# Hand-placed function tables on ScalarE, and experts' weights in 16 KB rows, in a two-layer hybrid backbone

**Profile.** How to read it: one execution, slowest core, us unless ns; L and a number is a source line. 1 busy time by engine, 2 the same in 40 slices (tenths; PEclk the granted TensorE clock), 3 DMA queues, 4 the chain that set the end, 5 groups by cost and what they waited for, 6 DMA issues and landing times. The chain is left out here.

```text
span 2943.6 us, 33357 instructions
## 1 busy us (share of the span) xinstructions
PE 2546.3 (87%) x12301; PEld 1503.2 (51%) x12302; DVE 656.6 (22%) x1566; ACT 591.7 (20%) x1232; POOL 219.9 (7%) x363
## 2 busy tenths in 40 slices
PE   7988989899999996977898959888999997877775
PEld 3554455554444444544544536646668884444443
DVE  1333251551010013000000033433341112000002
ACT  3232200552000002111111122320351011111111
POOL 5000000000000000111121200000000001111111
PEclk9988999999999997999999979899999997999997
DMA  7201102113555432999989532211213466999991
GB/s 255 72 29 50 43 1 71 22 37 125 197 193 193 171 143 118 397 419 420 403 344 391 215 113 75 64 49 38 58 44 115 150 246 254 419 418 414 411 398 49
DMA packets 186392, 561.04 MB, mean 191 GB/s; under 512 B 24058, under 2 KB 129080, under 8 KB 133824
## 3 DMA queue, kind: packets, MB, share of 16 engines
q1 hardware_dynamic: 170816, 536.04, 47.6%
q0 software_dynamic: 14656, 20.68, 2.1%
q10 hardware_dynamic: 832, 3.15, 0.3%
HBM read 562.40 MB, written 22.02 MB: 199 GB/s over the span
## 5 line engine op out<-in xcount | busy, mean ns | idle before, releaser
L1869 PE MATMUL banks<-arena,Y 128*64 128x256 f32 x4352 | 498.7, 385 | 103.0 <-DMA arena<-in_moe_w_gate_dram 55.4
L1869 PEld LDWEIGHTS banks<-arena,Y 128*64 128x64 f32 x4352 | 326.7, 139 | 297.6 <-issue 106.9
L564 PE MATMUL banks<-hT,arena 128*128 128x512 f32 (+1 forms) x1216 | 448.4, 525 | 26.1 <-ACTq L358 12.9
L564 PEld LDWEIGHTS banks<-hT,arena 128*128 128x128 f32 x1216 | 233.9, 194 | 226.9 <-issue 202.1
L1459 PE MATMUL banks<-hT,arena 128*128 128x512 f32 (+1 forms) x1024 | 337.0, 487 | 0.4 <-ACTq L358 0.4
L1459 PEld LDWEIGHTS banks<-hT,arena 128*128 128x128 f32 x1024 | 193.2, 190 | 140.9 <-issue 127.7
L1884 PE MATMUL banks<-arena,scr 128*64 128x512 f32 x1088 | 256.0, 613 | 6.1 <-ACT scr L1903 5.8
L1459 PE MATMUL banks<-Y,arena 128*128 128x512 f32 (+1 forms) x512 | 170.3, 486 | 0.0
L1884 PEld LDWEIGHTS banks<-arena,scr 128*64 128x64 f32 x1088 | 79.3, 140 | 135.7 <-issue 118.6
L1914 DVE TENSOR_TENSOR scr<-scr,banks 128x256 f32<-128x256 f32 x68 | 28.6, 421 | 530.8 <-PE banks L1869 530.8
L1459 PEld LDWEIGHTS banks<-Y,arena 128*128 128x128 f32 x512 | 97.3, 190 | 67.8 <-issue 61.2
(11 more groups left out here) (350 smaller groups left out, 2418.3 us busy)
## 6 DMA issues: line engine op xcount, KB each, us to landing
arena<-in_moe_w_gate_dram SPq DMA_DIRECT2D x59, 2048.0 KB, 15.1
arena<-in_moe_w_up_dram SPq DMA_DIRECT2D x59, 2048.0 KB, 15.2
arena<-in_moe_w_down_dram SPq DMA_DIRECT2D x59, 2048.0 KB, 15.1
arena<-in_w_in_dram SPq DMA_DIRECT2D x76, 1024.0 KB, 5.2
arena<-in_w_ada_dram SPq DMA_DIRECT2D x48, 1024.0 KB, 6.3
arena<-in_w_branch_dram SPq DMA_DIRECT2D x32, 512.0 KB, 3.4
arena<-in_w_out_dram SPq DMA_DIRECT2D x8, 1024.0 KB, 4.9
arena<-moe_outputs POOLq DMA_DIRECT2D x6, 1024.0 KB, 7.1
```

What stands on the lines that cost most here:

```text
L564: last = pe.matmul(bank[:, t["t0"]:], w, hT[:, k, t["t0"]:], start=(k == 0), stop=(k == KT - 1))
L1869: last = pe.matmul(ps[2 + j][BLK * q:BLK * q + BLK, 0:256], x, third(h, j)[:, 512 * k + 256 * q:512 * k + 256 * q + 256], start=(k == 0), ...
```

**Starting point.**

- median of 3 runs: 2949.99 us (2942.12 to 2952.26)
- the profiled execution, its own time: 2945.44 us
- its span: 2943.6 us
- PE busy: 2546.3 us (87%)
- DVE, ACT, POOL busy: 656.6, 591.7, 219.9 us
- mean granted clock of TensorE: 0.954
- moved by DMA: 561.04 MB, mean 191 GB/s

**Task.**

```python
D_MODEL, EXPERT_HIDDEN, MOE_EXPERTS, DEPTH, SEQ, CTX_LEN = 1024, 512, 32, 2, 256, 256

def rmsnorm(x, g):
    xf = x.astype(jnp.float32)
    y = xf * lax.rsqrt(jnp.mean(xf * xf, axis=-1, keepdims=True) + EPS)
    return y.astype(x.dtype) * g

def hier_moe(h, w_group, b_group, w_router, b_router, w_gate, w_up, w_down):
    ...
    def expert_block(args):
        xblk, e = args
        return (jax.nn.silu(xblk @ w_gate[e]) * (xblk @ w_up[e])) @ w_down[e]
    ...
    y_s = yb[dest] * gate_s[:, None].astype(h.dtype)
    return jnp.zeros_like(h).at[tok_s].add(y_s)
```

**Patch.** ScalarE's tables are now loaded by explicit instructions in the program. One set, which holds exponential, logarithm and the plain functions, serves Exp and Ln; Silu, Sigmoid and Sin each have their own. The loads stand at the beginning of the stretch that uses a set.

The gate, up and down matrices of an expert are laid down so that a partition holds one contiguous piece of 16 KB of each instead of two pieces of 8 KB. For gate and up that puts features 8p to 8p+7 on partition p. The token rows are written to DRAM in an order of features that fits this, by the ScalarE copies out of PSUM, in runs of four features. For down, partition p holds hidden units 4p to 4p+3, so the gate and up matmuls take their 256 moving columns as runs of two out of every four; they were contiguous before.

```diff
--- before.py
+++ after.py
@@ -379,9 +379,20 @@
                     last = pe.transpose(ps[g % 4][:, P * i:P * i + P], src(g, i), ident)
                 last.then_inc(sig("turned"), 1)
 
-        def scalar_turn(act, book, dst, g0=0, alone=False):
+        def scalar_turn_halved(act, book, g0):
+
+
+            b = book.base("turned", 8 - g0) - g0
+            book.base("turned_out", 4 - g0 // 2)
+            for g in range(g0, 8):
+                act.wait_ge(sig("turned"), b + g + 1)
+                dst = rowsY[:, g // 2, :].rearrange("p (x f c) -> p f x c", x=2, c=4)[:, 64 * (g % 2):64 * (g % 2) + 64, :, :]
+                act.activation(dst, ps[g % 4][:, :].rearrange("p (f x c) -> p f x c", x=2, c=4), ACT.Copy)\
+                   .then_inc(sig("odd_turned_out" if g % 2 else "even_turned_out"), 1)
+
+        def scalar_turn(act, book, dst, g0=0):
             b, h = book.base("turned", 8 - g0) - g0, book.base("turned_out", 4 - g0 // 2) - g0 // 2
-            for g in range(g0, 8, 1 if alone else 2):
+            for g in range(g0, 8, 2):
                 act.wait_ge(sig("turned"), b + g + 1)
                 act.activation(dst(g), ps[g % 4][:, :].rearrange("p (i t) -> p i t", i=4), ACT.Copy)\
                    .then_inc(sig("odd_turned_out" if g % 2 else "even_turned_out"), 1)
@@ -404,7 +415,18 @@
 
 
 
+        EXP, SILU, SIGMOID, SIN = "natural_log_exp_and_others", "silu_and_others", "sigmoid_and_others", "trig_and_small"
+        functions_loaded = [None]
+
+        def functions(act, name):
+
+
+            if functions_loaded[0] != name:
+                act.preload_act_table_set(name)
+                functions_loaded[0] = name
+
         def scalar_rms(act, book, L, which, t0=0, before=None):
+            functions(act, EXP)
             b = book.base("square", KT)
             for k in range(KT):
                 if which == 1:
@@ -573,6 +595,8 @@
         def scalar_project(act, L, phase, between=()):
 
             between = iter(between)
+            if phase == "ml":
+                functions(act, SILU)
             conv = [t for t in tiles if t["L"] == L and t["phase"] == phase and t["kind"] == "conv"]
 
             def turned_on(t):
@@ -581,12 +605,15 @@
                 if c:
                     act.wait_ge(sig("projection_by_vector"), c[0]["convs"])
                     qk = c[0]["out"][:, c[0]["t0"]:]
+                    functions(act, SILU)
                     act.activation(qk, qk, ACT.Silu).then_inc(sig("mlstm_qk"), 1)
 
             for t in tiles:
                 if t["L"] != L or t["phase"] != phase:
                     continue
                 q = t["q"]
+                if t["kind"] == "sigmoid":
+                    functions(act, SIGMOID)
                 act.wait_ge(sig("projected"), q + 1)
                 if t["kind"] == "conv":
                     cw, cb, n = t["extra"]
@@ -1296,9 +1325,11 @@
 
         def scalar_filters(act, L, book):
             for i in range(2):
+                functions(act, SIN)
                 act.wait_ge(sig("filter_angle"), 2 * L + i + 1)
                 act.activation(HA(i), HA(i), ACT.Sin).then_inc(sig("filter_sine"), 1)
                 yield
+            functions(act, EXP)
             for n in range(2):
                 act.wait_ge(sig("filter_windowed"), 2 * L + n + 1)
                 if n == 1:
@@ -1809,11 +1841,13 @@
             return sig(f"{name}_layer{L}")
 
 
+
+
         def rows_of_expert(ap):
-            return ap.rearrange("o (q p c) n -> p (o q) (c n)", q=2, p=P)
-
-        def halves(ap):
-            return ap.rearrange("p (q m) -> p q m", q=2)
+            return ap.rearrange("o (p c) n -> p (o c n)", p=P)
+
+        def hidden_half(w, k, q):
+            return w[:, 512 * k:512 * k + 512].rearrange("p (m x c) -> p m x c", x=2, c=2)[:, :, q, :]
 
         def sync_experts_ahead(sp, L):
             if L == 0:
@@ -1824,7 +1858,7 @@
                 for j, name in enumerate(names):
                     if x == 1:
                         sp.wait_ge(lk(f"{name}_loaded", L), 16)
-                    sp.dma_start(halves(third(x, j)), rows_of_expert(a["moe_" + name][L][x:x + 1, :, :]))\
+                    sp.dma_start(third(x, j), rows_of_expert(a["moe_" + name][L][x:x + 1, :, :]))\
                       .then_inc(lk(f"{name}_loaded", L), 16)
 
         def sync_moe(sp, L):
@@ -1844,7 +1878,7 @@
                         sp.wait_ge(lk("down", L), first + 1)
                     sp.sem_inc(sig("sync_steps"), 1)
                     src = a["moe_" + name][L][bass.ds(e, 1), :, :]
-                    sp.dma_start(halves(third_at(buf, j)), rows_of_expert(src)).then_inc(lk(f"{name}_loaded", L), 16)
+                    sp.dma_start(third_at(buf, j), rows_of_expert(src)).then_inc(lk(f"{name}_loaded", L), 16)
 
         def tensor_moe(pe, L):
             n = pairs(pe, L)
@@ -1867,7 +1901,7 @@
                             x = xe(h)[:, P * (k % 4) + BLK * (k // 4):P * (k % 4) + BLK * (k // 4) + BLK]
                             for q in range(2):
                                 last = pe.matmul(ps[2 + j][BLK * q:BLK * q + BLK, 0:256], x,
-                                                 third(h, j)[:, 512 * k + 256 * q:512 * k + 256 * q + 256],
+                                                 hidden_half(third(h, j), k, q),
                                                  start=(k == 0), stop=(k == KT - 1))
                         last.then_inc(lk("gate_up", L), 1)
                     pe.wait_ge(lk("hidden", L), b + 1)
@@ -2195,11 +2231,12 @@
             for L in range(DEPTH):
                 t0 = lo(L)
                 scalar_rms(act, book, L, 0, 0, first_modulation if L == 0 else None)
-                scalar_project(act, L, "ml", chain(idle(8), scalar_gates(act, L)))
+                scalar_project(act, L, "ml", chain(idle(10), scalar_gates(act, L)))
                 scalar_gate_columns(act, L)
                 meet(act, me, book)
                 scalar_mlstm(act, L, book)
                 meet(act, me, book)
+                functions(act, SIN)
                 scalar_project(act, L, "hy", chain(idle(2), scalar_filters(act, L, book)))
                 meet(act, me, book)
                 scalar_hyena(act, L, book)
@@ -2218,7 +2255,7 @@
                 scalar_merge(act, L, book)
                 meet(act, me, book)
                 scalar_rms(act, book, L, 1, t0)
-                scalar_turn(act, book, rows_dst(rowsY), 2 * (t0 // P), alone=True)
+                scalar_turn_halved(act, book, 2 * (t0 // P))
                 act.drain()
                 z = t0 // P
                 act.dma_start(hrows[L].rearrange("(t p h) n -> p t (h n)", p=P, h=2), rowsY[:, z:, :])\
```

**Effect.** The kernel now needs 1.6% more time.

The changed kernel takes 2992.57 us (median of 4 runs, 2985.83 to 2999.93), against 2947.11 us before (4 runs). The ratio is 1.0155, with a 95% interval of 1.0123 to 1.0186: the change makes the kernel slower by about 1.5%.

The account below looks back on a forecast made before the run. The prediction took weight transfers to bound the experts' stages and TensorE the rest, except waits for short ScalarE chains. From 2950 us it took 13 for tables and 7 for larger pieces, giving 2930 us, range 2902 to 2952.

Parts of the forecast that it names:

- Step 1: Experts' stages, about 900 us together: bound by weight transfers, with gate and up matmuls idling 103.0 us, mostly for weights.
- Step 2: Experts' weight transfers, some 880 us: 16 KB pieces halve the packets, gaining 0 to 2%, taken as 7 us.
- Step 3: Experts' loop: gathers wait behind larger packets, 0.5 us for each of 68 blocks, about 2965 us; any slower ending 0.13.
- Step 4: Gate and up matmuls: moving columns in runs of two cost almost nothing; 103.0 us of idle would hide a tenth more.
- The fear that gate and up would take 1.5 times as long: Gate and up matmuls: strided moving columns exceed the idle by 146 us, about 3080 us; any slower ending 0.13.
- Step 5: ScalarE table loads in RMS norms and mLSTM ends: loading saves 13 us; those in the experts' loop cost nothing.
- my sum: ScalarE table savings in the RMS norms and mLSTM ends, added as 4 + 4 + 5 = 13 us.

**Why the prediction was wrong.**

The prediction was 2930 us: 13 us less than before for the tables and 7 us less for the larger pieces of weights. The changed kernel took 2992.57 us, against 2947.11 before. It was slower because each block of the experts' loop waits for two landings of GpSimd's transfers in a row, and the larger pieces of weights make every landing longer.

**The main cause.** GpSimd's loop over the blocks gathers the token rows of a coming block and scatters the outputs of a finished one, and ahead of each it copies a column of indices and drains. That drain lasts until GpSimd's previous gather or scatter has landed: it ends less than 0.1 us behind that landing in the median, and over 90% of the gathers and scatters start less than 1 us behind it. One block therefore costs two landings in a row. With weights in 8 KB pieces a landing takes 6.6 us in the median (6.8 in the middle of the stage), so two of them and 0.8 us each make 15.2 us, about the 15.0 us that the 6.29 MB of an expert's three matrices take at 420 GB/s (an estimate from the rate that the profile shows while weights stream): the two chains were even. With 16 KB pieces a gather lands in 8.1 and a scatter in 7.6 us, and two with their 0.8 us each make 17.3 us. The gather comes late, TensorE waits for it (125.0 us, where it waited 12.5 us before), and gives the weights' buffers back later. The experts' stages grew by 61.4 us, 0.9 us for each of 68 blocks. That each half of this is needed was measured: with one drain a block instead of two the changed kernel took 2905.7 us, though its landings still took 8.0 and 8.2 us; and with nothing but the 8 KB pieces put back (the experts then compute something else, with the same amount of work) the landings were at 6.6 us again and the kernel took 2924.4 us.

That the size of the weights' pieces alone lengthens the landings is shown. How it does so is a reading: gathers and scatters share the 16 transfer engines with the weights, a packet of 8 KB held an engine for a median of 311 ns and one of 16 KB for 611 ns, and a small packet that takes turns with them would wait longer. No view here shows a packet in its queue. The Trainium skill ("DMA: Bandwidth & Descriptors", Queues, rings and completion order) says that an engine serves the queues that have work in turn and changes over only between packets. By that rule the landings would grow with the weights' packets, and the runs agree: 6.6 us with the small ones and 8.1 and 7.6 with the large ones.

**Step 1, "the experts' stages are bound by the transfers of weights": half right, and the step that failed.** Before the change the gate and up matmuls did idle 103.0 us, mostly for weights, at 390 GB/s in the inner part of the first layer's stage. But a second chain, GpSimd's two landings a block, ran beside it at nearly the same length, and the prediction's account had no such chain in it. Its sign in the trace before was GpSimd's timeline, where gathers and scatters alternated evenly, each with over 6 us of idle time put down to "issue":

```profile
1386.52 1.04 POOL L1929 DMA_INDIRECT Y<-moe_rows,gi  x1 [6.10 <-issue]
1387.56 0.20 POOL L1950 COPY si<-sidx 128x1 int32 x1
1394.15 1.03 POOL L1952 DMA_INDIRECT moe_outputs<-Y,si  x1 [6.39 <-issue]
1395.19 0.19 POOL L1945 COPY gi<-gidx 128x1 int32 x1
1401.78 1.04 POOL L1929 DMA_INDIRECT Y<-moe_rows,gi  x1 [6.40 <-issue]
```

From one gather to the next it is 15.26 us. POOL (GpSimd) was busy for only 7% of the span, which hid that it went from one landing to the next without a pause. And the chain was already binding in part: with tables by hand and the old layout, one drain instead of two took the kernel from 2925.18 to 2908.0 us.

**Step 2, the larger pieces give 0 to 2%, taken as 7 us: the wrong sign.** The packets themselves did get cheaper: 611 ns for 16 KB against 2 x 311. Over the 59 experts' loads that is at most 1.8% of the transfer time, about 16 us by estimate (59 times 15.0 us). It came out as a loss through the other chain. Even with one drain a block, the kernel with 16 KB pieces took 2905.7 us and the one with 8 KB pieces 2908.0 us, a difference that is not clear of noise. As the former also has its columns in runs of two, the gain of the pieces by themselves stays open.

**Step 3, gathers that wait behind larger packets as a milder way to end slower, about 2965 us: the nearest to what happened, at too low a price and too low a chance.** I priced it at 0.5 us a block and had no drain in it. The landing grew by 1.0 to 1.5 us, and two of them count in a block, the scatter's as well as the gather's; 0.9 us a block came through.

**Step 4, columns in runs of two cost almost nothing: mis-sized, but not the cause.** Transposes of rows read by fours (295 ns against 289) were no stand-in for these matmuls. With contiguous columns put back, the busy time of gate and up fell from 507.9 to 484.9 us: the runs of two cost 4.7% over contiguous columns. That kernel (whose experts then compute something else, with the same amount of work) took 2981.61 us, and its first experts' stage 588.7 us against 588.1, because TensorE waited for gathers there in either case. The Trainium skill ("SBUF — State Buffer", the part on cachelines in Door 1: The DMA port swizzle) says that accesses which stay twice or more in a 16-byte line go at full bandwidth. By that rule runs of two float32 numbers would be free here. The measured 4.7% differs from it, and the measurement decides. The fear that gate and up would take 1.5 times as long did not come true.

**Step 5, the tables give 13 us: right in kind and nearly in size.** With the tables alone the kernel took 2925.18 us against 2940.39, 15 us less, or 16 by the ratio of 0.9945. The loads fell from 93 automatic ones to 22. The 34 in the experts' loop had cost next to nothing, as predicted: the two stages took 1016.2 us with the tables alone and 1018.1 before. The mLSTM stages gave the most, for example in the first layer, where ScalarE's timeline before the change ended with

```profile
228.19 1.28 ACT L873 ACT_TABLE_LOAD   x1
229.49 0.31 ACT L873 ACTIVATE small<-small,eps_col 128x16 f32<-128x16 f32 x1
229.85 1.28 ACT L875 ACT_TABLE_LOAD   x1
231.14 0.21 ACT L875 ACTIVATE small<-small 128x16 f32<-128x16 f32 x1
```

and in the changed kernel with

```profile
225.57 0.31 ACT L902 ACTIVATE small<-small,eps_col 128x16 f32<-128x16 f32 x1
225.94 0.21 ACT L904 ACTIVATE small<-small 128x16 f32<-128x16 f32 x1
```

The end of the stage now has no load in it. Left out of my sum were the projections for Hyena, whose filters alternate sines, logarithms and exponentials: they shrank by about 2 us in each layer (124.6 to 122.6 and 97.7 to 95.8 us with the tables alone).

**What TensorE's clock added.** In the changed kernel the granted clock over the experts' stages was 0.92 and 0.89, against 0.95 and 0.97 before. Around a wait for a gather that landed at 1332.2 us it went like this (stretch, its length, busy us of PE, PEld, DVE, ACT and POOL, granted clock, DMA share, GB/s):

```profile
1316.00:1326.00 10.00, 9.47 (x77) 4.90 (x73) 1.11 (x2) 0.38 (x1) 1.24 (x2) 1.00 1.02 430
1326.00:1333.30 7.30, 1.54 (x6) 1.02 (x6) 0.00 (x0) 0.38 (x1) 0.29 (x1) 0.83 0.99 416
1333.30:1339.10 5.80, 5.80 (x19) 1.84 (x20) 0.00 (x0) 0.60 (x1) 0.94 (x2) 0.62 0.68 280
```

The middle stretch holds the wait of 5.8 us, and the granted clock fell within it. Behind it the clock was at 0.62 on the mean, so partly at its lower level of 1.2 GHz, and the sixteen down matmuls of the block took 5.81 us instead of the 3.65 us of a block without such a wait. When the waits went, this went too: with one drain a block the clock was 0.98 and 0.97, and the busy time of all down matmuls 248.5 us, against 295.0 in the changed kernel and, before the change,

```profile
L1884 PE MATMUL banks<-arena,scr 128*64 128x512 f32 x1088 | 256.0, 613 | 6.1 <-ACT scr L1903 5.8
```

So of the 56.5 us by which TensorE's busy time grew in the two stages, 39.0 are down matmuls at the lower clock. That doesn't make the clock the price of the loss: of the 23.0 us of matmul time that contiguous columns took out, 17.6 came back as waiting for gathers, and the first layer's stage stayed as long as it was. How much of the 61.4 us is the clock's and how much the late gathers' own wasn't separated.

**What to carry to other kernels.**

An engine that is busy 7% of the time can still set the pace: if its idle time between two DMAs is even and as long as a landing, look whether its drains wait for the landings. If they do, what lengthens a landing (here larger packets of another queue) lengthens the loop. Before making a bulk stream's packets larger, look for a short, latency-bound transfer that shares the engines with it. And where index columns are copied ahead of indirect DMAs, copy all of a turn's together ahead of one drain; here that was worth 17 us in the layout of before and over 80 us with the larger packets.

**What the runs showed of the hardware.**

- A drain on GpSimd between an index copy and an indirect DMA lasted until GpSimd's previous DMA had landed (median 8.2 and 7.5 us with 16 KB weight packets, 6.7 and 6.3 us with 8 KB); where the copies and the one drain came long after the last scatter it took 0.43 us.
- A packet of 8 KB took 311 ns and one of 16 KB 611 ns (medians), 26.3 and 26.8 GB/s for one of 16 transfer engines.
- Moving columns of float32 in runs of two out of four cost 4.7% over contiguous ones: 507.9 against 484.9 us for 4352 matmul instructions with 256 columns each.
- In a wait of 5.8 us TensorE's granted clock fell, and in the stretch behind it the clock was 0.62 on the mean and 16 matmuls took 5.81 instead of 3.65 us.
- With the weights in pieces of 16 KB instead of 8 KB, and nothing else changed, a gather of a block's token rows landed in 8.1 us instead of 6.6 and a scatter in 7.6 instead of 6.6 (medians of 68).
